# An attention input projection in ten parts of three rounded products, and the mLSTM's gates in one product

## The chip, the core and the metric

The kernel runs on one core of one Trainium2 chip. The core has a matrix engine (TensorE, PE in the profile; its weight loads are PEld), a vector engine (VectorE, DVE), a scalar engine (ScalarE, ACT), GpSimd (POOL) and SyncE (SP), which here issues DMA transfers. Each engine works through its own list of instructions in order; semaphores tie the lists together. Operands lie in SBUF, the products' sums in eight banks of PSUM. The metric is the device time of one execution, in microseconds (us), the median of several runs.

## The reference, cut to what matters

One step of a decoder layer for a prompt of 512 tokens and 8 decode sequences of 4 tokens, 544 rows of width 1024 in all. The normalised input h is multiplied by one wide matrix `w_in`; its columns feed two branches.

```python
z = h @ w_in + b_in
sizes = [M_WIDTH] * 4 + [M_HEADS, M_HEADS, A_WIDTH, 6 * KV_WIDTH, 3 * A_HEADS, D_MODEL, D_MODEL]
# mLSTM: q, k, v, o (1024 columns each), input and forget gates (4 columns each)
# attention: q (1024), six K/V blocks of 256 (compressed, selected, window), 3 x 16 branch gates
# q and the K halves are rotated (rope); each branch is then projected, gated from h, merged, projected out
```

All of it is float32. The change touches two pieces: the products for the 4 + 4 gate columns of the mLSTM, and those for the 2560 + 48 columns of attention. The rows of K and V that they give are also outputs (`p_cmp`, `p_slc`, `p_win` for the prompt and `s_cmp`, `s_slc`, `s_win` for the decode rows).

## The kernel before, in words

The program is a row of blocks: modulation, norm, mLSTM in, mLSTM prompt, mLSTM decode, mLSTM out, attention in, attention turn, compression, attention prompt, attention decode, branches, output projection, FFN. In each block every engine has a list written out by hand, and at a block's end all five engines meet at a barrier, so that a block lasts until the last of its lists is done, SyncE's list of DMA issues among them.

h lies in SBUF with its features on the partitions, as 8 k-tiles of 128 features by 544 rows (`h_fm`, `s.ht`). A ring of two buffers (`weights`, 8 k-tiles by 512 columns, 2 MB each) takes the chunks of `w_in`.

`block_mlstm_in` (from L531) makes 16 units of q and k, then the input gates and the forget gates as one product each (L651, four weight columns, 272 moving columns for each half of the rows), which ScalarE moves out with their biases (L713); TensorE waits for both (`fm_free`, `PAIRS + 18`) before it begins on v (L667).

`block_attention_in` (from L1299) goes over five chunks of 512 columns (two of q, three of K and V) and the 48 gate columns. For a chunk, `tm_units` (L268) multiplies each of the four prompt tiles of 128 rows with it: 8 k-tiles, each a float32 product of 128x128 by 128x512 (L277), which is issued as two records. The 32 decode rows follow in `dec_product` (L254): four k-tiles at a time beside each other in four groups of 32 output rows, which VectorE adds up (L262). VectorE moves each tile out with its bias (L1382) and rotates the first 16 of each 64 columns (L1392 to L1397). The gate columns come last (48 wide), then ScalarE's sigmoid (L1361), and SyncE writes the decode gates to memory for the next block.

SyncE's list in that block is, in order: the biases, the gate columns, the rope table, the copy of the window cache from memory to memory (8 x 508 rows of 2 KB, L1323), the compression weights in eight transfers of rows of 256 bytes (L1328), two small ones, the ring loads of chunks 2, 3 and 4 (L115, each once the buffer's last chunk is used), the stores of the new rows (L1337, L1345; the window's decode rows in eight small ones, L1342) and the decode gates (L1348). Chunks 0 and 1 are loaded in the block before.

The branches, the output projection and the FFN use split products: an operand x is rounded to the type fp32r by ScalarE (`high`), VectorE takes the rest x - high (`low`), and a float32 product becomes three of one record each, high by high, high by low and low by high (L218, L2447).

## Time and profile before

| | |
|---|---|
| time, median of 3 runs (range) | 2090.71 us (2081.10 to 2096.58) |
| the profiled execution | 2092.34 us, span 2090.7 us |
| mean granted clock of TensorE | 0.934 of 2.4 GHz |
| TensorE busy (weight loads) | 1924.4 us, 92% (1415.9 us, 68%) |
| VectorE, ScalarE, GpSimd busy | 829.8 us, 40%; 658.2 us, 31%; 104.2 us, 5% |
| DMA | 229.65 MB, mean 110 GB/s |

Read the shares as averages over stages with different limits. What a change in one stage is worth shows in that stage: which engine is never idle there, and what ends the waits. TensorE's busy time overlaps from product to product (a record's own duration is longer than the pace at which they follow each other), so the pace is read from the timeline, as the time of a run of records by their count. The attention input projection lies between 500 and 662 us of the span, the mLSTM's gates between 198 and 214.

### The profile page before, as it was taken

What the parts mean: (1) busy time and instruction counts of PE and PEld (TensorE: products, weight loads), DVE (VectorE), ACT (ScalarE), POOL (GpSimd) and SP (SyncE); (2) the same over time, 40 slices, a digit from 0 to 9 for tenths busy, and PEclk for the clock granted to TensorE, in tenths of its full rate; (3) what the DMA queues carried; (4) which work ended last, traced back from release to release, by engine and by line L of the source; (5) the groups of instructions that cost most, each with busy time, mean ns of one, the idle gap of its engine ahead of it and who ended that gap; (6) DMA issues with size and microseconds to landing.
All of it is one profiled execution on the core that took longest, in us unless ns stands there. A gap on an engine that the chain in (4) does not pass through costs nothing. (4 is left out here: it accounts for less than half of the span.)

```text
span 2090.7 us, 35686 instructions
## 1 busy us (share of the span) xinstructions
PE 1924.4 (92%) x13171; PEld 1415.9 (68%) x13171; DVE 829.8 (40%) x1915; ACT 658.2 (31%) x1448; POOL 104.2 (5%) x250
## 2 busy tenths in 40 slices
PE   5999978897999899999999999699999699999998
PEld 3776445453445655566777777499996499999676
DVE  2000235454221266653444444411115645454554
ACT  2011100032001366753443444311104345554433
POOL 0000000000000000002111110000000011121000
PEclk7999989998997599999999999699999799999999
DMA  8544110374611200016666664312223123323222
GB/s 288 175 161 163 40 42 16 109 262 164 209 62 43 70 20 1 2 40 191 192 188 187 195 194 128 100 61 81 81 81 116 41 82 93 87 80 101 84 81 81
DMA packets 189410, 229.65 MB, mean 110 GB/s; under 512 B 21639, under 2 KB 142412, under 8 KB 189011
## 3 DMA queue, kind: packets, MB, share of 16 engines
q1 hardware_dynamic: 180350, 198.92, 29.6%
q0 software_dynamic: 8960, 29.37, 4.5%
q8 instruction: 67, 1.10, 0.2%
q14 instruction: 33, 0.27, 0.0%
HBM read 212.72 MB, written 23.85 MB: 113 GB/s over the span
## 5 line engine op out<-in xcount | busy, mean ns | idle before, releaser
L218 PE MATMUL ps<-h_high,up_split_weights 128*128 128x272 f32 x1408 | 234.5, 289 | 6.5 <-DVE h_low L206 6.5
L218 PEld LDWEIGHTS ps<-h_high,up_split_weights 128*128 128x128 f32 x1408 | 199.5, 190 | 6.6 <-issue 6.6
L1537 PE MATMUL ps<-dc_segments_fm,cmp_w_sb 64*128 64x128 f32 x2048 | 147.1, 283 | 0.1
L218 PE MATMUL ps<-h_low,up_split_weights 128*128 128x272 f32 x704 | 146.5, 289 | 0.0
L277 PE MATMUL ps<-weights,h_fm 128*128 128x512 f32 x320 | 140.3, 599 | 3.2 <-DVEq L1367 1.8
L1537 PEld LDWEIGHTS ps<-dc_segments_fm,cmp_w_sb 64*128 64x128 f32 x2048 | 124.7, 187 | 20.9 <-issue 20.9
L2447 PE MATMUL ps<-ffn_out_split_weights,ffn_out_split_lhs 128*128 128x512 f32 x528 | 128.2, 402 | 1.5 <-DVE ffn_out_split_lhs L2514 1.5
L638 PE MATMUL ps<-h_fm,weights 128*128 128x272 f32 x512 | 124.2, 402 | 1.6 <-ACTq L696 1.6
L2447 PEld LDWEIGHTS ps<-ffn_out_split_weights,ffn_out_split_lhs 128*128 128x128 f32 x528 | 100.0, 191 | 35.4 <-issue 9.2
L1657 POOL DMA_DIRECT2D weights<-in_cache_cmp_kv x112 | 60.2, 537 | 1195.7 <-issue 1195.7
L638 PEld LDWEIGHTS ps<-h_fm,weights 128*128 128x128 f32 x512 | 98.0, 194 | 30.9 <-issue 7.6
L277 PEld LDWEIGHTS ps<-weights,h_fm 128*128 128x128 f32 x320 | 61.0, 192 | 81.9 <-issue 79.6
L218 PEld LDWEIGHTS ps<-h_low,up_split_weights 128*128 128x128 f32 x704 | 111.8, 190 | 0.0
L1775 ACT ACTIVATE prob<-ps,minus_max 128x31 f32<-128x31 f32 (+4 forms) x192 | 84.5, 447 | 62.4 <-DVE minus_max L1809 59.4
L1809 DVE TENSOR_REDUCE minus_max<-ps 128x1 f32<-128x31 f32 (+4 forms) x192 | 66.6, 385 | 62.6 <-PE ps L1729 62.3
L218 PE MATMUL ps<-h_high,branches_split_weights 128*128 128x272 f32 x512 | 89.4, 295 | 0.0
L1521 PE MATMUL ps<-ident_sb,weights 128*128 128x128 f32 x512 | 82.9, 287 | 3.2 <-ACTq L2072 2.1
L2080 ACT COPY k_turned<-ps 128x512 f32<-128x512 f32 x80 | 46.5, 585 | 117.9 <-PE ps L1968 117.8
L161 DVE TENSOR_TENSOR up_split_weights<-weights,up_split_weights 128x2048 fp32r<-128x2048 f32 x22 | 50.4, 2292 | 74.8 <-ACT up_split_weights L154 74.8
L218 PEld LDWEIGHTS ps<-h_high,branches_split_weights 128*128 128x128 f32 x512 | 74.4, 192 | 0.6
L1738 PE MATMUL ps<-ident_sb,prob 128*128 128x128 f32 (+1 forms) x384 | 64.4, 291 | 10.0 <-ACT prob_turned L1786 9.2
L154 ACT CAST up_split_weights<-weights 128x2048 fp32r<-128x2048 f32 x22 | 41.9, 1905 | 96.8 <-DMA weights<-in_w_up 81.2
(474 smaller groups left out, 3091.3 us busy)
## 6 DMA issues: line engine op xcount, KB each, us to landing
slc_pages<-in_cache_slc_kv SPq DMA_DIRECT2D x256, 128.0 KB, 2.2
weights<-in_cache_cmp_kv POOLq DMA_DIRECT2D x112, 256.0 KB, 3.7
weights<-in_w_in SPq DMA_DIRECT2D x13, 2048.0 KB, 7.7
weights<-in_w_up SPq DMA_DIRECT2D x44, 512.0 KB, 4.5
ada_rest_weights<-in_w_ada SPq DMA_DIRECT2D x16, 1024.0 KB, 7.4
mlstm_fm_then_residual<-in_state_C SPq DMA_DIRECT2D x8, 1024.0 KB, 6.2
out_s_C<-c_new SPq DMA_DIRECT2D x8, 1024.0 KB, 8.7
win_rows<-in_cache_win_kv SPq DMA_DIRECT2D x16, 512.0 KB, 3.6
```

The source lines that it names most:

```text
L161: dve.tensor_tensor(self.rounded[:, s, 1, :], raw, self.rounded[:, s, 0, :], ALU.subtract).then_inc(self.ready, 1)
L218: last = pe.matmul(out(half), a[:, k, c0:c0 + P], b[:, k, half * HALF:(half + 1) * HALF], start=k == 0 and n == 0, stop=k == KT - 1 and n ...
L277: last = pe.matmul(ps[0:rows(t), (at + t) % 5, 0:width], lhs[:, k, cols(t)], w[:, k, c0:c0 + width], start=k == 0, stop=k == ktiles - 1)
L638: last = pe.matmul(pair(u)[:, half], ring.view(c % 2)[:, k, P * j:P * (j + 1)], s.ht[:, k, half * HALF:(half + 1) * HALF], start=k == 0, s ...
L1521: last = pe.transpose(self.bank(v)[:, P * pg:P * (pg + 1)], source(first + pg)[:, 256 * kv + P * gp:256 * kv + P * (gp + 1)], self.s.ident[:])
L1537: last = pe.matmul(out[:, :, self.wide * h:self.wide * (h + 1)], s.w1[AD * o:AD * (o + 1), kv, at].rearrange("p a e -> p (a e)"), self.xt[ ...
L1657: eng.dma_start(pages[:, pg, :], cache[0, bass.ds(page, 1)].rearrange("o n x g d -> (o n) (x g d)")).then_inc(loaded, 16)
L1738: last = pe.transpose(s.ps[0:w, T_BANK(o), P * j:P * (j + 1)], held(n, o)[:, P * j:P * j + w], s.ident[:])
L1775: act.activation(held(n, o)[:, 0:keys(n)], s.ps[:, S_BANK(n, o), 0:keys(n)], ACT.Exp, bias=nmax[:, u % 16:u % 16 + 1], accum_out=sums[:, n ...
L1809: last = dve.tensor_reduce(nm, s.ps[:, S_BANK(n, o), 0:keys(n)], X, ALU.max, negate=True)
L2080: act.copy(kT[:, (v // 2) % 2, v % 2, :], s.ps[:, 6 + v % 2, :]).then_inc(k_moved, 1)
L2447: last = pe.matmul(s.ps[0:rows(t), t, :], x[:, k, cols(t)], w[:, k, :], start=k0 + k == 0 and term == 0, stop=k0 + k == ktiles - 1 and ter ...
```

## The change

Part one, in `block_mlstm_in`: the weight columns of the two gates are loaded into one array of 36 columns (input gates in 0 to 3, forget gates in 32 to 35, zeros between, by a memset of VectorE that SyncE waits for), and one product gives both; ScalarE then moves the two groups of rows out one after the other.

Part two, in `block_attention_in` and the two helpers that it needs: the prompt's rows are multiplied in split form. h is rounded into `attention_fm` (which was scratch here) and its rest is put in place of h; each chunk is worked as two parts of four k-tiles; ScalarE rounds a part into the place of `qT_prompt`, and VectorE puts the rest in place of the weights in the ring. A part's decode rows need the unsplit weights, so the decode product of a chunk is made before VectorE splits it. The gate columns are split as well, and their products stand before the tenth part. In the next block VectorE adds the two halves of h up again.

```diff
+def rounded_view(nc, name, shape):
+    n = 4
+    for size in shape[1:]:
+        n *= size
+    return nc.alloc_sbuf_tensor_at(name, shape, F32R, offset=nc.sbuf_base - n)
...
-        wg = sb("gate_weights", [P, KT, 2 * MH])
+        wg = sb("gate_weights", [P, KT, GATE_ROW + MH])
...
-            sp.dma_start(wg[:], matrix(w_in, O_MI, 2 * MH)).then_inc(small_in, 16)
+            sp.wait_ge(wg_zeroed, 1)
+            for n in range(2):
+                sp.dma_start(wg[:, :, GATE_ROW * n:GATE_ROW * n + MH], matrix(w_in, O_MI + MH * n, MH)).then_inc(small_in, 16)
...
-            pe.wait_ge(small_in, 48)
-            for n in range(2):
-                pe.wait_ge(fm_free, 17 + n)
-                for k in range(KT):
-                    for half in range(2):
-                        last = pe.matmul(pair(16 + n)[0:MH, half], wg[:, k, MH * n:MH * (n + 1)],
-                                         s.ht[:, k, half * HALF:(half + 1) * HALF], start=k == 0, stop=k == KT - 1)
-                last.then_inc(fm_done, 1)
+            pe.wait_ge(small_in, 64)
+            pe.wait_ge(fm_free, 17)
+            for k in range(KT):
+                for half in range(2):
+                    last = pe.matmul(pair(16)[0:GATE_ROW + MH, half], wg[:, k, :],
+                                     s.ht[:, k, half * HALF:(half + 1) * HALF], start=k == 0, stop=k == KT - 1)
...
+            act.wait_ge(fm_done, 17)
             for n in range(2):
-                act.wait_ge(fm_done, 17 + n)
-                last = act.activation(halves(s.gates[:, n, :]), pair(16 + n)[0:MH], ACT.Identity, bias=s.gate_bias[:, n:n + 1])
+                last = act.activation(halves(s.gates[:, n, :]), pair(16)[GATE_ROW * n:GATE_ROW * n + MH], ACT.Identity,
+                                      bias=s.gate_bias[:, n:n + 1])
                 last.then_inc(fm_free, 1)
...
+        high, low = s.hat_rounded[:, :, 0:SEQ], s.ht_rounded[:, :, 0:SEQ]
+        h = s.ht[:, :, 0:SEQ]
+        w_high = [s.qT_rounded[:, n] for n in range(2)]
+        tmp = s.kT[:].rearrange("p a b n -> p (a b n)").rearrange("p (k t h d) -> p k t h d", k=4, t=PT_, h=AH)
...
+        loads = lambda c: (ring.loaded[c % 2], 16 * (ring.uses[c % 2] + c // 2 + 1))
+        raw = lambda n: ring.view(n // 2 % 2)[:, HALF_K * (n % 2):HALF_K * (n % 2 + 1), :]
+        w_low = lambda n: ring.whole_rounded[:, KT * 256 * (n % 4):KT * 256 * (n % 4 + 1)].rearrange("p (k n) -> p k n", n=512)
+        DEC_BANK = lambda c: 4 + c % 2
...
-            for c in range(2, 5):
-                ring.load(sp, c % 2, matrix(w_in, O_AQ + 512 * c), after=(tm_done, TILES * (c - 1)))
+            for c in range(2, CHUNKS):
+                ring.load(sp, c % 2, matrix(w_in, O_AQ + 512 * c), after=(tile_done, PT_ * (c - 1)))
+            sp.wait_ge(gated, 1)
+            sp.dma_start(s.gate_scratch, s.branch_gates[0:DEC, PT_, :]).then_inc(s.gate_stored, 16)
...
-            sp.wait_ge(gated, 1)
-            sp.dma_start(s.gate_scratch, s.branch_gates[0:DEC, PT_, :]).then_inc(s.gate_stored, 16)
...
-            for c in range(5):
-                ring.await_load(pe, c % 2)
-                tm_units(pe, s.ht, ring.view(c % 2), s.ps, tm_free, tm_done, TILES * c)
-            pe.wait_ge(small_in, 48)
-            tm_units(pe, s.ht, wg, s.ps, tm_free, tm_done, TILES * 5, width=48)
+            def decode_rows(c):
+                pe.wait_ge(*loads(c))
+                if c >= 2:
+                    pe.wait_ge(dec_free, c - 1)
+                dec_product(pe, s.ps[:, DEC_BANK(c), :], s.ht, ring.view(c % 2), 0, KT, KT).then_inc(dec_done, 1)
+            def terms(n, t, k):
+                kt = HALF_K * (n % 2) + k
+                wh, wl = w_high[n % 2][:, k, :], w_low(n)[:, k, :]
+                for term, (x, w) in enumerate(((high, wh), (high, wl), (low, wh))):
+                    last = pe.matmul(s.ps[:, t, :], x[:, kt, cols(t)], w, start=kt == 0 and term == 0,
+                                     stop=kt == KT - 1 and term == 2)
+                return last
+            def part(n):
+                c, second = n // 2, n % 2
+                if n == 0:
+                    for k in range(HALF_K):
+                        pe.wait_ge(*((first_split, k + 1) if k < HALF_K - 1 else (w_split, 1)))
+                        pe.wait_ge(h_split, k + 1)
+                        for t in range(PT_):
+                            last = terms(n, t, k)
+                else:
+                    pe.wait_ge(w_split, n + 1)
+                    for t in range(PT_):
+                        if not second:
+                            pe.wait_ge(tile_free, PT_ * (c - 1) + t + 1)
+                        for k in range(HALF_K):
+                            if n == 1 and t == 0:
+                                pe.wait_ge(h_split, HALF_K + k + 1)
+                            last = terms(n, t, k)
+                        if second:
+                            last.then_inc(tile_done, 1)
+                if not second:
+                    last.then_inc(part_done, 1)
+            def gates():
+                pe.wait_ge(g_split, 1)
+                for t in range(PT_):
+                    for k in range(KT):
+                        for term, (x, w) in enumerate(((high, wg_high), (high, wg_low), (low, wg_high))):
+                            last = pe.matmul(s.ps[:, GATE_BANK, 48 * t:48 * (t + 1)], x[:, k, cols(t)], w[:, k, :],
+                                             start=k == 0 and term == 0, stop=k == KT - 1 and term == 2)
+                last.then_inc(gates_done, 1)
+                dec_product(pe, s.ps[:, GATE_DEC_BANK, :], s.ht, wg, 0, KT, KT, 48).then_inc(gates_done, 1)
+            decode_rows(0)
+            decode_rows(1)
+            for n in range(PARTS):
+                if n == PARTS - 1:
+                    gates()
+                part(n)
+                if n % 2 == 0 and 1 <= n // 2 < CHUNKS - 1:
+                    decode_rows(n // 2 + 1)
...
+            def cut(n):
+                act.wait_ge(*loads(n // 2))
+                if n >= 2:
+                    act.wait_ge(*((tile_done, PT_ * (n // 2)) if n % 2 else (part_done, n // 2)))
+                act.copy(w_high[n % 2], raw(n)).then_inc(w_cut, 1)
+            def cut_h(k):
+                act.copy(high[:, k, :], h[:, k, :]).then_inc(h_cut, 1)
+            act.wait_ge(*loads(0))
+            for k in range(HALF_K):
+                act.copy(w_high[0][:, k, :], raw(0)[:, k, :]).then_inc(first_cut if k < HALF_K - 1 else w_cut, 1)
+                cut_h(k)
+            cut(1)
+            for k in range(HALF_K, KT):
+                cut_h(k)
+            act.wait_ge(small_in, 48)
+            act.copy(wg_high[:], wg[:]).then_inc(g_cut, 1)
+            for n in range(2, PARTS):
+                cut(n)
+            act.wait_ge(gates_free, 2)
...
+            def rest(n):
+                dve.wait_ge(w_cut, n + 1)
+                dve.wait_ge(dec_done, n // 2 + 1)
+                dve.tensor_tensor(w_low(n), raw(n), w_high[n % 2], ALU.subtract).then_inc(w_split, 1)
+            def rest_h(k):
+                dve.wait_ge(h_cut, k + 1)
+                dve.tensor_tensor(low[:, k, :], h[:, k, :], high[:, k, :], ALU.subtract).then_inc(h_split, 1)
...
+            dve.wait_ge(dec_done, 1)
+            for k in range(HALF_K):
+                dve.wait_ge(*((first_cut, k + 1) if k < HALF_K - 1 else (w_cut, 1)))
+                dve.tensor_tensor(w_low(0)[:, k, :], raw(0)[:, k, :], w_high[0][:, k, :], ALU.subtract) \
+                    .then_inc(first_split if k < HALF_K - 1 else w_split, 1)
+                rest_h(k)
+            rest(1)
+            for k in range(HALF_K, KT):
+                rest_h(k)
+            dve.wait_ge(small_in, 48)
+            dve.wait_ge(g_cut, 1)
+            dve.tensor_tensor(wg_low[:], wg[:], wg_high[:], ALU.subtract).then_inc(g_split, 1)
+            evacuate_decode(0)
+            evacuate_decode(1)
+            for c in range(CHUNKS):
+                if c == CHUNKS - 1:
+                    dve.wait_ge(gates_done, 1)
+                    gate_bias = bias[:, WIDE:WIDE + 48].unsqueeze(1).to_broadcast([P, PT_, 48])
+                    dve.tensor_tensor(s.branch_gates[:, 0:PT_, :], s.ps[:, GATE_BANK, 0:PT_ * 48].rearrange("p (t n) -> p t n", t=PT_),
+                                      gate_bias, ALU.add).then_inc(gates_free, 1)
+                    dve.wait_ge(gates_done, 2)
+                    out = s.branch_gates[0:DEC, PT_, :]
+                    bank = s.ps[:, GATE_DEC_BANK, 0:48]
+                    sum_groups(dve, link, out, bank, dve.tensor_tensor(out, bank[0:DEC], bias[0:DEC, WIDE:WIDE + 48], ALU.add)) \
+                        .then_inc(gates_free, 1)
+                evacuate(c, 0)
+                if 2 * c + 2 < PARTS:
+                    rest(2 * c + 2)
+                for t in range(1, PT_):
+                    evacuate(c, t)
+                if 2 * c + 3 < PARTS:
+                    rest(2 * c + 3)
+                if 1 <= c < CHUNKS - 1:
+                    evacuate_decode(c + 1)
+                rotate_chunk(c)
...
+            for k in range(KT):
+                dve.tensor_tensor(s.ht[:, k, 0:SEQ], s.hat_rounded[:, k, 0:SEQ], s.ht_rounded[:, k, 0:SEQ], ALU.add)
```

The order of instructions moves at three places. Names: `h_fm` is h, `weights` the ring, `weights_rounded`, `qT_prompt_rounded`, `attention_fm_rounded` and `h_fm_rounded` are views of the same memory in the type fp32r, in which the rests of the weights, the rounded weights, the rounded h and the rest of h lie; `branch_gate_weights` are the 48 gate columns, `cmp_w_sb` the compression weights, `out_s_win<-in_cache_win_kv` the copy of the window cache; `ps` is PSUM.

SyncE in the attention block, from the copy of the window cache on. Before:

```order
L1323 DMA out_s_win<-in_cache_win_kv 8x16x16256
L1328 DMA cmp_w_sb<-in_cmp_w 64x16x64 x8
L1330 DMA position_rows<-in_cmp_pe 64x64
L1331 DMA cmp_w_sb<-in_cmp_w 64x2x64
L115 DMA weights<-in_w_in 128x8x512 x3
L1337 DMA out_p_cmp<-kv_prompt 128x4x512
L1345 DMA out_s_cmp<-kv_dec 32x512
L1337 DMA out_p_slc<-kv_prompt 128x4x512
L1345 DMA out_s_slc<-kv_dec 32x512
L1337 DMA out_p_win<-kv_prompt 128x4x512
L1342 DMA out_s_win<-kv_dec 4x512 x8
L1348 DMA gate_scratch<-branch_gates 32x48
```

and now:

```order
L1350 DMA out_s_win<-in_cache_win_kv 8x16x16256
L1355 DMA cmp_w_sb<-in_cmp_w 64x16x64 x8
L1357 DMA position_rows<-in_cmp_pe 64x64
L1358 DMA cmp_w_sb<-in_cmp_w 64x2x64
L124 DMA weights<-in_w_in 128x8x512 x3
L1362 DMA gate_scratch<-branch_gates 32x48
L1366 DMA out_p_cmp<-kv_prompt 128x4x512
L1374 DMA out_s_cmp<-kv_dec 32x512
L1366 DMA out_p_slc<-kv_prompt 128x4x512
L1374 DMA out_s_slc<-kv_dec 32x512
L1366 DMA out_p_win<-kv_prompt 128x4x512
L1371 DMA out_s_win<-kv_dec 4x512 x8
```

The three ring loads keep their place behind the compression weights. The decode gates are written first now, ahead of all new rows, and the window's rows come last.

TensorE in that block. Before, its last five rows (each chunk is such a pair of a row of prompt tiles and a row of decode rows, five pairs in all, and the gates are a sixth):

```order
L254 MATMUL ps<-weights,h_fm 32x512 x8
L277 MATMUL ps<-weights,h_fm 128x512 x32
L254 MATMUL ps<-weights,h_fm 32x512 x8
L277 MATMUL ps<-branch_gate_weights,h_fm 128x48 x32
L254 MATMUL ps<-branch_gate_weights,h_fm 32x48 x8
```

Now, around the decode rows of chunk 2 (the end of part 2 ahead of them, part 3 behind them):

```order
L1392 MATMUL ps<-qT_prompt_rounded,attention_fm_rounded 128x512
L1392 MATMUL ps<-weights_rounded,attention_fm_rounded 128x512
L1392 MATMUL ps<-qT_prompt_rounded,h_fm_rounded 128x512
L263 MATMUL ps<-weights,h_fm 32x512 x8
L1392 MATMUL ps<-qT_prompt_rounded,attention_fm_rounded 128x512
L1392 MATMUL ps<-weights_rounded,attention_fm_rounded 128x512
L1392 MATMUL ps<-qT_prompt_rounded,h_fm_rounded 128x512
```

The decode rows of chunk 2, the first user of that chunk, stand between the two parts of chunk 1. And at the end of the block, the last gate products, the decode rows' gates and the beginning of the tenth part:

```order
L1425 MATMUL ps<-branch_gate_high,attention_fm_rounded 128x48
L1425 MATMUL ps<-branch_gate_low,attention_fm_rounded 128x48
L1425 MATMUL ps<-branch_gate_high,h_fm_rounded 128x48
L263 MATMUL ps<-branch_gate_weights,h_fm 32x48 x8
L1392 MATMUL ps<-qT_prompt_rounded,attention_fm_rounded 128x512
L1392 MATMUL ps<-weights_rounded,attention_fm_rounded 128x512
L1392 MATMUL ps<-qT_prompt_rounded,h_fm_rounded 128x512
```

There are 96 of the gate products, in threes as here, and the gates stand ahead of the last part and no longer at the end.

## Rows read from the trace of the kernel before

**Rows 1.** Groups by line, TensorE: pieces, count; busy us, mean ns; idle before.

```profile
L277 PE MATMUL ps<-weights,h_fm 128*128 128x512 f32 x320 | 140.3, 599 | 3.2 <-DVEq L1367 1.8 <-DMA weights<-in_w_in 1.4
```

**Rows 2.** Timeline 480 to 700: start us, length us, what, count [idle before, releaser].

```profile
500.38 29.39 PE L277 MATMUL ps<-weights,h_fm 128*128 128x512 f32 x64 [1.81 <-DVEq L1367]
...
562.58 27.73 PE L277 MATMUL ps<-weights,h_fm 128*128 128x512 f32 x64 [1.44 <-DMA weights<-in_w_in]
```

**Rows 3.** Timeline of SyncE's DMA issues, 470 to 720.

```profile
503.06 49.15 SPq L1328 DMA_DIRECT2D cmp_w_sb<-in_cmp_w  x8
...
554.38 38.22 SPq L115 DMA_DIRECT2D weights<-in_w_in  x3
...
656.43 0.37 SPq L1337 DMA_DIRECT2D out_p_win<-kv_prompt  x1
656.85 4.44 SPq L1342 DMA_DIRECT2D out_s_win<-kv_dec  x8
661.54 0.32 SPq L1348 DMA_DIRECT2D gate_scratch<-branch_gates  x1
```

**Rows 4.** Windows: stretch, length, five engines' busy time, granted clock, DMA share, GB/s.

```profile
520.00:530.00 10.00, 10.00 (x27) 4.15 (x29) 0.89 (x2) 0.00 (x0) 0.00 (x0) 1.00 0.48 208
```

**Rows 5.** Timeline of TensorE, 640 to 700.

```profile
649.28 1.92 PE L254 MATMUL ps<-weights,h_fm 128*32 128x512 f32 x16
651.13 8.23 PE L277 MATMUL ps<-branch_gate_weights,h_fm 128*128 128x48 f32 x64
659.29 0.55 PE L254 MATMUL ps<-branch_gate_weights,h_fm 128*32 128x48 f32 x16
662.30 0.48 PE L1443 MATMUL ps<-ident_sb,position_rows 64*64 64x64 f32 x4 [2.46 <-PEq L1305]
```

**Rows 6.** Timeline of TensorE, 186 to 250, the mLSTM's gates.

```profile
188.70 7.58 PE L638 MATMUL ps<-h_fm,weights 128*128 128x272 f32 x32
...
197.95 14.83 PE L651 MATMUL ps<-h_fm,gate_weights 128*4 128x272 f32 x64
212.71 1.06 PE L345 MATMUL ps<-pick_rows,ada_rest_rows 128*128 128x9 f32 x8
213.63 20.85 PE L667 MATMUL ps<-weights,h_fm 128*128 128x512 f32 x48
```

**Rows 7.** Timeline of ScalarE, 186 to 250.

```profile
212.82 0.71 ACT L713 ACTIVATE gate_rows<-ps,gate_bias 4x544 f32<-4x544 f32 x1 [6.57 <-PE ps L651]
```

**Rows 8.** Timeline of TensorE, 1575 to 1640, the output projection.

```profile
1580.83 13.65 PE L2447 MATMUL ps<-mixer_out_split_weights,mixer_out_split_lhs 128*128 128x512 f32 x48 [2.41 <-DVE mixer_out_split_lhs L2514]
...
1608.10 11.40 PE L2447 MATMUL ps<-mixer_out_split_weights,mixer_out_split_lhs 128*128 128x512 f32 x48
1619.43 1.06 PE L254 MATMUL ps<-weights,mixed_fm 128*32 128x512 f32 x8
```

**Rows 9.** Timeline from 1936 on, TensorE, a decode product.

```profile
1935.05 1.94 PE L254 MATMUL ps<-weights,ffn_hidden_fm 128*32 128x512 f32 x8 [5.78 <-PEq L2584]
```

**Rows 10.** The page, DMA issues: count, KB each, us to landing.

```profile
weights<-in_w_in SPq DMA_DIRECT2D x13, 2048.0 KB, 7.7
```

**Rows 11.** Timeline of ScalarE, 1575 to 1640, a cut of weights.

```profile
1582.98 1.90 ACT L154 CAST mixer_out_split_weights<-weights 128x2048 fp32r<-128x2048 f32 x1
```

**Rows 12.** Timeline of VectorE, 1575 to 1640, the rest of a cut.

```profile
1584.91 2.29 DVE L161 TENSOR_TENSOR mixer_out_split_weights<-weights,mixer_out_split_weights 128x2048 fp32r<-128x2048 f32 x1 [0.52 <-ACT mixer_out_split_weights L154]
```

**Rows 13.** Timeline of VectorE, 495 to 665.

```profile
649.38 0.69 DVE L1382 TENSOR_TENSOR kv_prompt<-ps,attention_bias 128x512 f32<-128x512 f32 x1 [6.17 <-PE ps L277]
...
651.98 2.13 DVE L262 TENSOR_TENSOR kv_dec<-ps,kv_dec 32x512 f32<-32x512 f32 x3
```

**Rows 14.** Windows of L277 alone: length, TensorE and weight loads busy (count), clock.

```profile
657.00:657.50 0.50, 0.50 (x7) 0.50 (x6) 0.87 0.53 139
657.50:658.00 0.50, 0.50 (x4) 0.50 (x3) 0.50 0.92 348
```

**Rows 15.** Timeline of VectorE, 655 to 700, the next block.

```profile
685.57 0.15 DVE L1474 COPY pe_bias<-ps 64x2 f32<-64x2 f32 x1 [22.54 <-PE ps L1465]
```

More of the change, by code:

```diff
@@ L541, in block_mlstm_in @@
     COLUMNS, ROWS = 3, 4
+    GATE_ROW = 32
     with ExitStack() as ctx:
@@ L644, in _ @@
                     spread_rest(u // 2 - 1)
[L646 to L653 removed]
+            pe.wait_ge(small_in, 64)
[4 more added lines that the diff above has]
+                                     s.ht[:, k, half * HALF:(half + 1) * HALF], start=k == 0, stop=k == KT - 1)
+            last.then_inc(fm_done, 1)
             spread_rest(len(CHUNKS) - 1)
@@ L730, in _ @@
             dve.sem_inc(tm_free, V_BANKS)
+            dve.memset(wg[:], 0.0).then_inc(wg_zeroed, 1)
             dve.memset(s.va[:, :, :, MD:MD + 1], 1.0)
@@ new lines, in rest_h, with place @@
+            def rest_h(k):
+                dve.wait_ge(h_cut, k + 1)
+                dve.tensor_tensor(low[:, k, :], h[:, k, :], high[:, k, :], ALU.subtract).then_inc(h_split, 1)
+            def place(c, t):
+                r = rows(t)
+                if c < 2:
+                    return s.q_tm[0:r, t, 512 * c:512 * (c + 1)].rearrange("p (h g d) -> p g h d", g=2, h=R), \
+                        lambda ap: ap.rearrange("p (g h d) -> p g h d", g=2, h=R)
+                out = s.kv[0:r, t, 512 * (c - 2):512 * (c - 1)] if t < PT_ else s.kv_dec[:, 512 * (c - 2):512 * (c - 1)]
+                return out, lambda ap: ap
@@ new lines, in evacuate, with evacuate_decode @@
+            def evacuate(c, t):
+                dve.wait_ge(tile_done, PT_ * c + t + 1)
+                out, form = place(c, t)
+                dve.tensor_tensor(out, form(s.ps[:, t, :]), form(bias[:, 512 * c:512 * (c + 1)]), ALU.add).then_inc(tile_free, 1)
+            def evacuate_decode(c):
+                dve.wait_ge(dec_done, c + 1)
+                out, form = place(c, PT_)
+                bank = s.ps[:, DEC_BANK(c), :]
+                first = dve.tensor_tensor(out, form(bank[0:DEC]), form(bias[0:DEC, 512 * c:512 * (c + 1)]), ALU.add)
+                sum_groups(dve, link, out, bank, first, form).then_inc(dec_free, 1)
@@ L1397, in rotate, with rotate_chunk @@
                 return dve.tensor_tensor(x2, w[2], w[3], ALU.add)
-            for c in range(6):
-                for t in range(TILES):
-                    evacuate(c, t).then_inc(tm_free, 1)
-                dve.wait_ge(tm_free, TILES * (c + 2))
+            def rotate_chunk(c):
+                dve.wait_ge(tile_free, PT_ * (c + 1))
+                dve.wait_ge(dec_free, c + 1)
                 if c == 1:
@@ L1413, in _ @@
                     dve.wait_ge(kv_ready, c - 1)
-                elif c == 5:
-                    dve.tensor_copy(bias[0:1, 0:1], rope[0:1, 0, 0:1]).then_inc(gate_sum, 1)
+            dve.wait_ge(dec_done, 1)
[33 more added lines that the diff above has]
+                rotate_chunk(c)
+        for c in range(CHUNKS):
+            ring.uses[c % 2] += 1
 def block_attention_turn(nc, s):
```

43 lines of the change are left out of this document (19 added, 24 removed).

## The prediction

> **What bounds the kernel now.** I read the groups by line first. TensorE is busy for 92% of the span, and the products that the change rewrites are the 160 wide products of the attention input projection: each issues two records, and the 320 records are 140.3 us [rows 1]. The timeline of that stage shows them back to back, 64 records in 27.73 us, 0.433 us a record, 0.867 us a product, and one short wait: chunk 2 starts at 562.58, 1.44 us late, behind the DMA of its weights [rows 2]. So before the change TensorE bounds the stage, and the load of chunk 2 is only just in time.
>
> The queue of SyncE says why. It issues the eight loads of the compression weights from 503.06 for 49.15 us, behind the copy of the window cache from memory to memory, and only then, at 554.38, the load of chunk 2 [rows 3]. It waited for no engine there: the DMA engines moved 208 GB/s all the while [rows 4]. What TensorE does cannot bring that load forward. The reader should keep two numbers: the stage begins at 500.38, and the weights of chunk 2 are there at 562.58, 62.2 us later.
>
> At the end the narrow gate product runs to 659.84, and the next block starts TensorE at 662.30 [rows 5]; the last stores of SyncE, 656.43 to 661.86, lie beside the gate product [rows 3].
>
> **The mLSTM gates.** Today two products with four weight columns each issue 64 records in 14.83 us [rows 6]. One product with 36 columns issues 32. Time goes by the moving columns (0.232 us a record with four weight columns; 128 weight columns take 7.58 us for 32, 0.237 [rows 6]), so 7.41 us go. Something comes back: TensorE waits for both evacuations before its next product. Today only the second is left, from 212.82 for 0.71 us [rows 7], and TensorE goes on at 213.63 [rows 6]. After it, two evacuations follow the product, 0.71 us more. Net -6.70 us, on TensorE's path. It could be 0 if the wide weights cost more, and no more than 7.41. The memset and the second small load stand at the block's start, and their product at its end: nothing.
>
> **The rounded products.** Each wide product becomes three of one record. The output projection has this very form, 128x128 against 128x512, in parts of 48: from 1608.10 to 1619.43 one part takes 11.33 us, 0.236 us a record, at 2.4 GHz [rows 8]. Ten parts are 113 us against 137 us today (160 times 0.867, less the drain that overlaps): some 24 us of TensorE's work go. The page "TensorE: Matmul & The Clock Gate", section "Back-to-back issue gap", gives a stream of 512 columns at full clock as 512/2.4 plus 2.5 ns, 216 ns; by it the seven parts that count below would be 6.7 us shorter and the result 2093.7. The row decides, since it is of the same form.
>
> **Why the 24 us do not arrive.** TensorE now does the decode rows of chunks 0 and 1, and then parts 0, 1 and 2, before it waits for chunk 2 (the decode rows of chunk 2 stand ahead of part 3 in its queue). That work is two decode products of 1.92 us each [rows 5], twice that at 1.2 GHz [rows 9], and three parts of 11.33 to 13.65 us [rows 8]: it ends between 538 and 545. The weights land at 562.58 as before, because SyncE's list ahead of that load is unchanged. TensorE stands idle for 18 to 24 us, and part 3, whose operands are in place, is stuck behind the waiting decode product. The cutting of h and of the first weights is hidden in that idle time too, unless it costs over 18 us. So I sum from 562.58, in the times of the trace:
>
> - decode rows of chunk 2, at 1.2 GHz after the idle time: twice the 1.94 us that eight records took there [rows 9], 3.88: to 566.46.
> - part 3, started at 1.2 GHz: 13.65, as the first part of the output projection [rows 8]: to 580.11.
> - parts 4 to 8, 5 times 11.33: to 636.76. The decode rows of chunks 3 and 4, 1.92 each [rows 5]: to 640.60.
> - The loads of chunks 3 and 4 are issued when parts 3 and 5 are done and are needed one part, 11.33 us, later; such a load takes 7.7 us [rows 10]: nothing. If that cover went, some 3 us each.
> - Cutting a part takes ScalarE 1.90 us [rows 11] and VectorE 2.29 us [rows 12], plus at most four evacuations of 0.69 us [rows 13] ahead of it: 7 us in a part of 11.33: nothing.
> - the gate product: 96 rounded products of 48 columns, a form that the trace does not have. The nearest row is today's 64 records of 48 columns, 8.23 us [rows 5]. They ran at 2.4 GHz until about 657.4 and then at 1.2 GHz [rows 14]: 6.27 us of one and 1.96 us of the other make 0.113 us a record at the full clock and 0.227 us at half. I take the fall as early as there: 55 records in 6.27 us, 41 at 0.227, together 15.6 us. The ends are 10.8 (no fall) and 21.8 us (half from the start). With 0.55 us for the decode gates [rows 5]: to 656.75. The same page, section "LDWEIGHTS", has a load of 128 columns as 128/1.2 = 107 ns; by it 96 would be 10.3 us and the result 2095.1, but it leaves out the fall that the row shows.
> - part 9, begun at 1.2 GHz: 13.65 again (11.33 if the clock holds): to 670.40.
> - the end, which is new. The last chunk's window rows are stored after the last part now, with no gate product beside them: one evacuation, 0.69 us [rows 13]; from the last decode sum, 654.11 [rows 13], to the issue of the store, 656.43 [rows 3], is the rotation, 2.32 us; the nine stores, 656.43 to 661.29, 4.86 us of SyncE [rows 3]; and from SyncE's last issue to TensorE's start 0.44 us [rows 3, 5]. 8.31 us: to 678.71.
>
> Today that moment is 662.30, so the stage becomes 16.4 us longer. The eight additions that restore h in the turn block, under 0.7 us each, 5.6 us in all, lie in a stretch in which VectorE waits 22.54 us for TensorE [rows 15]: nothing. The rows of the compressed and selected branches are stored later, beside part 9, and nobody waits for them in this block.
>
> **The sum.** -6.70 + 16.4 = +9.7 us on the profiled execution's 2092.34, which stands 1.63 us above the median of 2090.71: 2102.0 there, **2100.4** as a median. That is 0.5% slower, inside the 1% (20.9 us) that a measurement of this kernel can tell.
>
> **The rivals.**
>
> The clock holds (20%). The rounded gate products keep TensorE at 2.4 GHz: 4.8 us less for them and 2.3 for part 9, 2093.3. For it: the decode products and parts around them run at the full clock. Against it: the only narrow product in the trace lost the clock [rows 14].
>
> The load is in time (5%). If the load of chunk 2 were there when part 2 ends, at about 541.5, then the decode rows at 1.92 and part 3 at 11.33 would end at 554.8 and not at 580.1: 25.4 us less, 2075.0. For it: only that TensorE asks earlier. Against it: the load was issued with no engine to wait for, at the end of a queue of transfers [rows 3, 4].
>
> Narrow rounded products cost double (9%), the way to clearly slower. If a rounded product of 48 columns takes the time of the two records that a product issues today, there are 192 such times: 55 in 6.27 us and 137 at 0.227 make 37.4 us, 21.8 more, 2122.2. It passes 1% slower when the mean of the 96 passes 0.28 us, against 0.16 in my sum. For it: no rounded product under 272 columns stands in the trace. Against it: those of 272 and 512 columns issue one record each.
>
> The gates of the mLSTM give nothing (3%): the wider weights cost what the second product did, 2107.1. Against it: four columns and 128 pass at one pace now.
>
> **How the numbers follow.** My forecast has the other 63%. Its bounds, 10.8 to 21.8 us for the gates, are 2095.6 to 2106.6. With the clock that holds at 2093.3 and the spread of the runs, 2081 to 2097, about its median, the range is 2087 to 2111; left out are the load in time and the double price. Faster by over 1% (under 2069.8) takes the load in time, a clock that holds and more: 3%. Slower by over 1% (over 2111.6): the double price, and a little of the forecast's own upper end: 11%. The rest, 86%, is within 1%.
>
> **What would show it.** In the profile after: TensorE idle for some 20 us in the middle of the projection, ended by the DMA of the weights and followed by a decode product at 1.2 GHz; the load of chunk 2 issued some 54 us after the block's start, as now; parts of 11.3 us; the narrow gate products at 0.11 us, then 0.23; the granted clock at half in part 9; the block's end on SyncE's row stores; 32 records in place of 64 for the mLSTM gates. I am wrong if there is no wait at chunk 2, or if the eight stores lie beside other work.

## The result, and the profile after

| | before | after |
|---|---|---|
| median of 20 runs each (range) | 2088.09 us (2079.89 to 2096.58) | 2093.98 us (2084.84 to 2096.70) |
| ratio, with its 95% interval | | 1.0028 (1.0015 to 1.0041): +5.8 us (3.1 to 8.6) |
| profiled execution; granted clock | 2092.34 us; 0.934 | 2089.60 us; 0.932 |

The kernel is 0.3% slower. The sum on the path had been +9.7 us; the forecast of 2100.4 lies 12.3 us above this median of before, which is 2.6 us under the median of three runs that it was added to. The two profiled executions stand the other way round, by 2.7 us, so this pair alone cannot be read as the change; more profiles below say which part of it can.

**The mLSTM's gates**, in the timelines of TensorE and ScalarE of the kernel after (start, length, instruction, [idle before, releaser]):

```profile
195.84 7.53 PE L663 MATMUL ps<-h_fm,gate_weights 128*36 128x272 f32 x32
203.30 1.06 PE L354 MATMUL ps<-pick_rows,ada_rest_rows 128*128 128x9 f32 x8
204.96 20.87 PE L679 MATMUL ps<-weights,h_fm 128*128 128x512 f32 x48 [0.60 <-ACT gate_rows L725]
```

```profile
203.47 1.44 ACT L725 ACTIVATE gate_rows<-ps,gate_bias 4x544 f32<-4x544 f32 x2 [6.90 <-PE ps L663]
```

Against [rows 6, 7]: 32 records in place of 64, at the same pace, then two evacuations one after the other before TensorE goes on to v. From the gates' start to v: 15.68 us before, 9.12 now, 6.56 less.

**The attention projection**, TensorE in the kernel after. The groups of the stretch first (count | busy, mean ns | idle before), then its timeline:

```profile
L1392 PE MATMUL ps<-qT_prompt_rounded,attention_fm_rounded 128*128 128x512 f32 x160 | 64.7, 404 | 0.0
L263 PE MATMUL ps<-weights,h_fm 128*32 128x512 f32 x80 | 12.8, 783 | 26.4 <-DMA weights<-in_w_in 24.7 <-PEq L2929 1.7
```

```profile
490.75 5.34 PE L263 MATMUL ps<-weights,h_fm 128*32 128x512 f32 x32 [1.66 <-PEq L2929]
...
529.30 0.40 PE L1392 MATMUL ps<-qT_prompt_rounded,h_fm_rounded 128*128 128x512 f32 x1
554.42 3.64 PE L263 MATMUL ps<-weights,h_fm 128*32 128x512 f32 x16 [24.72 <-DMA weights<-in_w_in]
557.99 0.80 PE L1392 MATMUL ps<-qT_prompt_rounded,attention_fm_rounded 128*128 128x512 f32 x1
...
645.41 0.39 PE L1425 MATMUL ps<-branch_gate_high,h_fm_rounded 128*128 128x48 f32 x1
645.73 0.55 PE L263 MATMUL ps<-branch_gate_weights,h_fm 128*32 128x48 f32 x16
...
659.54 0.40 PE L1392 MATMUL ps<-qT_prompt_rounded,h_fm_rounded 128*128 128x512 f32 x1
668.20 0.48 PE L1599 MATMUL ps<-ident_sb,position_rows 64*64 64x64 f32 x4 [8.26 <-PEq L1322]
```

The 160 products of two records, 140.3 us [rows 1], are 480 products of one record now (three groups of 160; one stands here). Their work is shorter, and one hole of 24.72 us takes the place of the wait of 1.44 us in [rows 2]. It ends with the DMA of chunk 2's weights. SyncE's issues in the kernel after say why:

```profile
492.21 0.86 SPq L1350 DMA_DIRECT2D out_s_win<-in_cache_win_kv  x1
493.12 51.21 SPq L1355 DMA_DIRECT2D cmp_w_sb<-in_cmp_w  x8
...
546.52 48.12 SPq L124 DMA_DIRECT2D weights<-in_w_in  x3
...
662.99 0.37 SPq L1366 DMA_DIRECT2D out_p_win<-kv_prompt  x1
663.40 4.26 SPq L1371 DMA_DIRECT2D out_s_win<-kv_dec  x8
```

The list ahead of the load is about as long as in [rows 3] (the eight small loads take 51.21 us, against 49.15), and the stores of the window rows lie uncovered at the end, where TensorE waits 8.26 us in place of 2.46 [rows 5]. The windows of the same profile (stretch, length, TensorE busy (count), granted clock, DMA share, GB/s):

```profile
529.70:554.42 24.72, 0.00 (x1) 0.54 0.83 208
554.42:558.00 3.58, 3.58 (x17) 0.50 0.00 0
629.50:634.00 4.50, 4.50 (x42) 1.00 0.00 0
634.00:636.00 2.00, 2.00 (x12) 0.56 0.00 0
646.00:650.00 4.00, 4.00 (x25) 0.50 0.22 81
652.00:660.00 8.00, 7.94 (x35) 1.00 0.42 147
```

After the hole the clock stands at 1.2 GHz (0.50). It falls there again 4.6 us into the narrow gate products and stays down until some 5 us into part 9, which takes 13.7. The stage, here always from its first product to the first product of the next block, took 177.45 us against 161.92.

**What nobody had forecast** lies in the next blocks. The compression's products, before and after:

```profile
693.90 10.51 PE L1537 MATMUL ps<-pc_segments_fm,cmp_w_sb 64*128 64x64 f32 x96
```

```profile
697.90 5.58 PE L1695 MATMUL ps<-pc_segments_fm,cmp_w_sb 64*128 64x64 f32 x96
```

The instructions are the same, at half clock in one execution and at full clock in the other. From the first turn (the transposition that opens the next block) to the first hidden product (the first that reads `pc_hidden`, behind these 96) it is 44.45 us before and 37.62 after, 6.83 less. With -6.56 and +15.53 that makes +2.1, so it hides most of the loss in this pair; the executions differ by -2.7, and the other 4.9 us lie in other stages and are not explained. Whether the compression's clock belongs to the change, the experiments had to say.

### The profile page after: what moved, and what is told of

Same layout as the page of the kernel before. It is cut to its first block and busy times, and to the rows that moved or that the text cites. A ratio compares the mean times of both kernels' runs of the same rounds, so it can differ in the third digit from the quotient of the medians.

```text
span 2088.0 us, 36083 instructions
## 1 busy us (share of the span) xinstructions
PE 1890.1 (91%) x13331; PEld 1445.9 (69%) x13331; DVE 861.7 (41%) x1942; ACT 682.2 (33%) x1470; POOL 104.5 (5%) x250
## 5 line engine op out<-in xcount | busy, mean ns | idle before, releaser
L1734 DVE COPY dc_segments_fm<-ps 128x512 f32<-128x512 f32 x64 | 44.3, 692 | 70.4 <-PE ps L1679 69.5
L1679 PEld LDWEIGHTS ps<-ident_sb,weights 128*128 128x128 f32 x512 | 60.5, 149 | 16.8 <-issue 5.6
```

The costliest lines, as they stand in the source:

```text
L1679: last = pe.transpose(self.bank(v)[:, P * pg:P * (pg + 1)], source(first + pg)[:, 256 * kv + P * gp:256 * kv + P * (gp + 1)], self.s.ident[:])
L1734: copy(self.xt[:, u % 2, :, gp, at:at + per], self.bank(v).rearrange("p (s n) -> p n s", n=STRIDE)).then_inc(done, 1)
```

## The experiments

Theory: the change costs what its own two places show, and the hole at chunk 2 comes from the copy of the window cache, which stands ahead of the loads and which nobody waits for. Rivals: another wait is behind it; the clock of the compression belongs to the change.

**One part alone (e1).** The kernel before with only the hunks of the change in `block_mlstm_in`.

```diff
-        wg = sb("gate_weights", [P, KT, 2 * MH])
+        wg = sb("gate_weights", [P, KT, GATE_ROW + MH])
...
```

> Part one of the change alone: the mLSTM gates as one product, the attention projection as it was before. Theory A (the prediction's, and what the pair of traces shows): the stretch from the last tile of the mLSTM's projection to the first product of v shrinks from 15.7 us to 9.1 us, nothing takes it back, so 6.6 us less than before (2081.5 against 2088.1, a ratio near 0.997). Rival B: the time is taken back later in that stage, because something else sets its end; no change, ratio 1.000. In either case the attention projection has the lines of before (about 162 us from its first product to the first product of the next block), and the products L537 x96 of the compression are at half clock (about 10.5 us for 96) if their clock hangs on the attention projection as it was written before, or take 5.6 us in some executions if it is chance.

Measured: ratio 0.9953 (0.9931 to 0.9975), -9.8 us (-14.4 to -5.2). From the gates to v its profile has 9.11 us. So the 6.6 us are kept; rival B falls. Its compression (L1537 in the kernel before, L1542 here) ran at half clock.

```profile
194.91 7.53 PE L654 MATMUL ps<-h_fm,gate_weights 128*36 128x272 f32 x32
202.37 1.06 PE L345 MATMUL ps<-pick_rows,ada_rest_rows 128*128 128x9 f32 x8
204.02 20.87 PE L670 MATMUL ps<-weights,h_fm 128*128 128x512 f32 x48 [0.60 <-ACT gate_rows L716]
```

**The copy moved (e2).**

```diff
-            sp.dma_start(a["s_win"][0, :, 0:WIN - NT].rearrange("b w x g d -> b w (x g d)"),
-                         a["cache_win_kv"][0, :, NT:WIN].rearrange("b w x g d -> b w (x g d)")).then_inc(s.new_stored, 16)
             for odd in range(2):
...
                 ring.load(sp, c % 2, matrix(w_in, O_AQ + 512 * c), after=(tile_done, PT_ * (c - 1)))
+            sp.dma_start(a["s_win"][0, :, 0:WIN - NT].rearrange("b w x g d -> b w (x g d)"),
+                         a["cache_win_kv"][0, :, NT:WIN].rearrange("b w x g d -> b w (x g d)")).then_inc(s.new_stored, 16)
```

> The changed kernel with one thing moved: the copy of the sliding window's cache, which stands ahead of the loads of the weights in SyncE's list, is issued behind the loads of chunks 2 to 4. Theory A: the copy alone makes the load of chunk 2 late (63.7 us after the start of the stage); without it the weights are there before TensorE asks for them, the idle time of 24.7 us ahead of chunk 2's decode rows and about 2 us of products at half clock behind it go, and the stage takes about 151 us in place of 177.5: 26.7 us less than the changed kernel, a ratio near 0.990 to the kernel before. Rival B: another wait takes its place, the rounding and splitting of chunk 2 on ScalarE and VectorE or the loads of chunks 3 and 4 behind the copy's rows in the queues; then less than 10 us of it is won, ratio above 0.998. Rival C: the copy, which now moves later, holds up the stores of the rows or the loads of the next block, and idle time of 10 us or more stands between the projection and the compression.

Measured: ratio 0.9868 (0.9836 to 0.9901); stage 150.41 us, 27.0 less than the changed kernel's mean of 177.40 (four profiles, below). SyncE's issues, then TensorE at chunk 2:

```profile
491.06 13.11 SPq L1353 DMA_DIRECT2D cmp_w_sb<-in_cmp_w  x8
...
517.44 49.02 SPq L124 DMA_DIRECT2D weights<-in_w_in  x3
566.50 0.80 SPq L1359 DMA_DIRECT2D out_s_win<-in_cache_win_kv  x1
```

```profile
528.48 1.92 PE L263 MATMUL ps<-weights,h_fm 128*32 128x512 f32 x16
530.33 0.50 PE L1392 MATMUL ps<-qT_prompt_rounded,attention_fm_rounded 128*128 128x512 f32 x1
```

Behind the copy the eight small issues took 51.21 us; without it 13.11. The decode rows of chunk 2 follow part 2 with no idle time and at full clock. The copy alone made the hole; rival B falls, and so does rival C: the wait ahead of the next block is 8.23 us, as in the changed kernel.

**The gates behind the tenth part (e3), and both moves (e4).**

```diff
             for n in range(PARTS):
-                if n == PARTS - 1:
-                    gates()
                 part(n)
                 if n % 2 == 0 and 1 <= n // 2 < CHUNKS - 1:
                     decode_rows(n // 2 + 1)
+            gates()
```

(VectorE's evacuation of the gates and SyncE's store of them move to the ends of their lists in the same way.)

> The changed kernel with the products of the branch gates moved behind the tenth part. Theory A: the 16 us of gates then cover the evacuation of the tenth part, its rotation, the store of p_win and the window rows, so that the wait ahead of the next block falls from 8.3 us to about 2.5 us as before, and the tenth part, which no longer stands behind the thin products, is at the full clock and 2.3 us shorter: 8 us less than the changed kernel, about 2 us less than the kernel before (ratio 0.999). Rival B: the tail does not shrink, because the turn waits for the gates' own evacuation or store in place of the window rows; within 2 us of the changed kernel (ratio 1.002). On the compression: if its clock hangs on how long TensorE stands idle ahead of the next block, this kernel, with a short idle time, has the products x96 at half clock (about 10.5 us) as the kernel before has; if it is chance or hangs on something else, it may have them in 5.6 us as the changed kernel has.

> Both moves together in the changed kernel: the copy of the window's cache behind the loads, and the branch gates behind the tenth part. Theory A: the two gains lie at different places and add up, 26.7 and 8 us, so about 34.7 us less than the changed kernel: a stage of about 143 us, a ratio near 0.986 to the kernel before, the fastest of all. Rival B: with both, the copy meets the stores of the last parts and the window rows wait for it; then no more than the gain of the better move alone, ratio about 0.990. Rival C: if the compression is at half clock behind a short idle time and at full clock behind a long one, 5 to 7 us of the second gain is given back there.

Measured: e3 0.9996 (0.9971 to 1.0020), stage 170.17 us, 7.2 less than after; e4 0.9849 (0.9816 to 0.9882), 2057.66 us, stage 143.02, 34.4 less. The wait ahead of the turn is short again, in e3 as in e4 (e4's row):

```profile
633.50 0.48 PE L1597 MATMUL ps<-ident_sb,position_rows 64*64 64x64 f32 x4 [2.29 <-PEq L1322]
```

The gains add up, and e4 beats both kernels, by 31.5 us (24.7 to 38.4) against before. The compression ran at full clock in e3 and e4 behind a short wait too, so the length of that wait doesn't decide its clock.

**The other part alone, and repeats.** The kernel before with all hunks but those in `block_mlstm_in` (e5, e12), the kernel before three times more (e6, e8, e11) and the changed one three times (e7, e9, e10), unedited.

> Part two of the change alone: the attention projection in ten parts as three products, the mLSTM's gates as they were before. Theory A (the parts add up, and the compression's clock is chance): from the first product of the stage to the first product of the next block about 177.5 us in place of 161.9, the mLSTM's gates 15.7 us as before, the time 9 to 16 us above before, ratio 1.004 to 1.008. Theory B (the compression's clock hangs on the projection in three products, as the profiles of four such kernels at full clock and of two others at half clock suggest): the block of turns and compression takes 43 us in place of 50 in this profile too, and the time is 5 to 9 us above before, ratio 1.0025 to 1.0045.

> The kernel before once more, for a second profile of it. If the clock of the compression is chance of the execution, the block from the first turn to the first product of the prompt's attention takes 43 us here or 50 us as in the first profile; if it belongs to the projection as written before, 50 us again. The first 42 us, up to the first turn of the normed rows, should take 38.8 to 40.5 us as in the five other kernels if the 42.15 us of the first profile were chance.

> The changed kernel once more, for a second profile of it. If the clock of the compression belongs to the projection in three products, the block of turns and compression takes 43 us again and x96 of its products 5.6 us; if it is chance, 50 us are as likely. The stage itself should repeat to within 1 us: 177.5 us with 24.7 us of idle time ahead of chunk 2.

> The kernel before a third time. The same as for its second profile: 50 us from the first turn to the prompt's attention in every execution if the clock there belongs to the kernel, a mixture of 43 and 50 us if it is chance.

> The changed kernel a third time. So far the compression (from the first turn to the first hidden product) took 37.6 us in both profiles of it, and 44.45 us in all of the kernel before. Theory A: the clock there falls out by chance in each execution, and the share of full-clock executions of the changed kernel is below one; a 44.4 here would show it. Theory B: it belongs to the changed kernel; 37.6 again. The stage itself 177 us in both.

> The changed kernel a fourth time, for the same question: 37.6 us from the first turn to the first hidden product if the clock there belongs to the kernel, 44.4 in some executions if it is chance.

> The kernel before a fourth time. Its stage took 161.9, 166.0 and 165.3 us: the load of chunk 2 landed 62.2, 64.2 and 63.9 us after the start of the stage, and where TensorE stood idle above 3 us for it the products behind came back at half clock, 1.7 us more. Expected: a landing between 62 and 64.5 us, and by it a stage of 162 or of about 165.5 us, nothing between; the compression 44.45 us if its clock belongs to the kernel, 37.6 if it is chance.

> Part two of the change alone, once more (ten parts as three products, the mLSTM's gates as before). Its first profile had the compression at half clock (44.45 us), though its projection is that of the changed kernel, which had it at full clock twice. If that is chance of the execution, 37.6 us is possible here; if the mLSTM's gates of the change are what brings the full clock, 44.45 us again.

e5 was timed at 1.0066 (1.0043 to 1.0088), +13.8 us (9.0 to 18.3). The profiles, in us:

| kernel | idle at chunk 2 | stage | turn to first hidden product |
|---|---|---|---|
| before | 1.44; 3.48; 3.13; 2.56 | 161.92; 165.95; 165.29; 164.07 | 44.45; 44.45; 44.45; 42.00 |
| after | 24.72; 24.41; 25.07; 24.98 | 177.45; 177.01; 177.55; 177.60 | 37.62; 37.67; 37.52; 37.50 |
| e1 | 1.49 | 162.03 | 44.44 |
| e5, e12 | 23.80; 24.53 | 175.23; 177.29 | 44.45; 37.64 |

Two things follow. The first profile of the kernel before, on which the prediction rests, had the shortest wait at chunk 2 of the four. After the waits of 3.48 us (e6) and 3.13 us (e8), the products behind ran partly at half clock as well. Here are e6 and, for comparison, e11 and the kernel before cut behind the projection (c1, below):

```profile
553.26 1.92 PE L254 MATMUL ps<-weights,h_fm 128*32 128x512 f32 x16
558.66 29.43 PE L277 MATMUL ps<-weights,h_fm 128*128 128x512 f32 x64 [3.48 <-DMA weights<-in_w_in]
...
559.47 27.73 PE L277 MATMUL ps<-weights,h_fm 128*128 128x512 f32 x64 [2.56 <-DMA weights<-in_w_in]
...
559.46 29.43 PE L277 MATMUL ps<-weights,h_fm 128*128 128x512 f32 x64 [2.75 <-DMA weights<-in_w_in]
```

The expectation that there is nothing between 162 and 165.5 us was wrong: e11 waited 2.56 us, kept the clock (64 records in 27.73 us) and took 164.07, of which 1.1 us is its gate products (9.28 us, against 8.23 in the first profile). In c1, behind a wait of 2.75 us, the 64 records took 29.43.

And the compression's clock is fixed by neither half of the change. With the gates alone (e1) it was at half, and e5 and e12, which are one program, came out as

```profile
705.84 10.51 PE L1690 MATMUL ps<-pc_segments_fm,cmp_w_sb 64*128 64x64 f32 x96
```

```profile
705.02 5.58 PE L1690 MATMUL ps<-pc_segments_fm,cmp_w_sb 64*128 64x64 f32 x96
```

The granted clock was 0.50 in the first and 1.00 in the second.

**Cut programs (c1 to c4).** Both kernels, ended behind the projection or behind the compression, to time those stretches without the rest.

```diff
                         block_compress_prompt(nc, s)
+                        finish(nc, [(s.new_stored, 224), (s.gate_rows_in, 256)])
+                        return
```

> The kernel before, ended behind the attention projection; all that follows is left out. It serves as the base for the changed kernel cut at the same place: about 665 us (the first 662 us of the span and the last stores).

> The changed kernel, ended behind the attention projection; all that follows is left out. By the terms of the profiles, the stage +13.1 us (177.4 against 164.3, means of four executions each) and the gates of the mLSTM -6.6, it should be 6.5 us slower than the kernel before cut at the same place, between 4 and 9; by the sum of the prediction +9.7.

> The kernel before, ended behind the prompt's compression; all that follows is left out. Some 47 us more than cut behind the projection if the compression has half the clock in timed executions as in profiled ones (44.45 us and its end), some 40 us if it has the full clock.

> The changed kernel, ended behind the prompt's compression; all that follows is left out. Theory A (the gain of 6.3 us in the compression belongs to the changed kernel in timed executions too): 0 to 1 us slower than the kernel before cut at the same place. Theory B (timed executions fall out alike in both kernels there): 6.5 us slower, as behind the projection.

| five runs each | before | after | after less before |
|---|---|---|---|
| to the projection: mean (median) | 663.92 (666.55) | 669.72 (669.19) | +5.8 (+2.6) |
| to the compression: mean (median) | 707.91 (709.52) | 710.19 (709.49) | +2.3 (0.0) |

To the projection the difference fits the terms' +6.5, but the runs of one kernel spread over 8 us, and five of each can't tell it from the prediction's +9.7. From there to the end of the compression the kernel before took 44.0 us more (means), between the 47 and the 40 that c3's expectation gives for half and full clock, and the changed one 40.5. So the difference shrinks by 3.5 us (2.6 by the medians), between theory A's 6.3 and theory B's 0. The five runs don't settle it: those of c3 lie between 699.32 and 713.00 us, and without its two longest (712.25 and 713.00) the difference to the compression is +5.4. But c3's profile has the kernel before at full clock there, in its own instructions:

```profile
686.39 5.58 PE L1537 MATMUL ps<-pc_segments_fm,cmp_w_sb 64*128 64x64 f32 x96
```

So both kernels can have both clocks, and in the profiles they had the full one in unequal shares: in 1 of 6 with the projection as before, in 9 of 10 with the new one. The turn and the compression issue the same products in both kernels; what differs is when that stretch begins, what TensorE did ahead of it, and VectorE's eight additions at its start. The Trainium skill, on the page "TensorE: Matmul & The Clock Gate", in "Part 1: The HAM clock gate", says that the watch on TensorE's activity is free-running and isn't reset when a kernel starts, so that the moment of a change depends on where in it the first product falls. The two outcomes of one program, 10.51 us in e5 and 5.58 in e12, are compatible with that, and no run here shows the watch itself. Why the shares are so unequal stays open.

## Why the prediction came out as it did

The direction, the place and the mechanism held; the size was 3.9 us too large on the path (+9.7 against +5.8). The step that failed is a term of the sum, the stage's **+16.4 us**: by the means of four profiles each it is +13.1. Its parts, in the prediction's order, against the kernel after:

| step | predicted | measured |
|---|---|---|
| mLSTM's gates | -6.70 | -6.56 |
| weights of chunk 2, from the stage's start | 62.2 | 63.67 (idle 24.7; forecast 18 to 24) |
| decode rows of chunk 2, at half clock | 3.88 | 3.57 |
| parts 3 and 4 | 24.98 | 22.99 |
| decode rows and parts 5 to 8 | 49.16 | 48.58 |
| 96 gate products | 15.6 | 16.17 |
| decode gates, part 9 | 14.20 | 14.21 |
| the end | 8.31 | 8.26 |
| the stage after | 178.3 | 177.45 |
| the stage before | 161.92 | 161.92 to 165.95, mean 164.31 |

The stage after was right to 0.9 us, mainly through two errors of opposite sign, and that is luck: the weights landed 1.5 us later, and part 3 was back at full clock after 1.3 us (three products of 0.80, 0.63 and 0.46 us), not after the output projection's slow start [rows 8]. What was off most is the number that was subtracted from it. The prediction called the 1.44 us at chunk 2 "only just in time" and subtracted a stage of 161.92 us as if it were the kernel's; the mean of four executions is 164.31, and the first was the shortest of them (c3, the kernel before cut further on, has 163.99; e1, with the same projection, 162.03). With means, the stage is +13.1 and the sum +6.5, against 5.8 measured (3.1 to 8.6). The same sum can be made for the other kernels, timed by themselves: the stage of their profiles less 164.31, and -6.6 where the gates are changed.

| kernel | by the terms | measured |
|---|---|---|
| e1 | -6.6 | -9.8 (-14.4 to -5.2) |
| e5 | +12.0 | +13.8 (9.0 to 18.3) |
| e3 | -0.7 | -0.8 (-6.1 to 4.2) |
| e2 | -20.5 | -27.6 (-34.3 to -20.7) |
| e4 | -27.9 | -31.5 (-38.4 to -24.7) |

The compression's clock, a gain of up to 6.3 us, isn't in these sums. After, e1, e3, e4 and e5 lie in their intervals without it; e2's -20.5 lies just outside, and with the gain it would be -26.8.

The timed runs alone don't prove this account. With the prediction's 161.92 and a gain of 3 to 5 us in the compression, all six kernels would fit too (e1, whose projection is unchanged, without the gain). That the stage before is longer than 161.92 is read from the profiles, and so is the compression's gain. Both in full, at the shares of the profiles (1 of 6 and 9 of 10, about 4.6 us), would make +1.9, below the measured interval, so the timed executions have less of one of them. Of which, no run here says; how much of the gain they have is what the cut programs left open.

Two smaller readings of the prediction were off. The 137 us for the old products were some 1.5 us low (five chunks of 27.73 us [rows 2] make 138.7, and they overlap by less than 0.1 us each); the sum doesn't use them. And a difference inside 1% could be told after all: with 20 runs each, 5.8 us stands clear of zero.

- **What bounds the kernel**: right. The hole is where it was put, its end is the load, and SyncE's list sets the load (e2). That the 24 us of TensorE's saving don't arrive was right, and e2 gives them back: the rival in which the load is in time didn't happen here, and its price of 25.4 us is near the 27.0 that e2 won.
- **The pace of the rounded products**: 96 of them begin from 582.84 to 604.98, 0.233 us each (0.236 forecast). The Trainium skill's formula for the gap of a single product at full clock ("TensorE: Matmul & The Clock Gate", "Back-to-back issue gap") gives 216 ns for 512 columns, 7% under it, and the 131 ns that the section has for a sustained stream is further off; the row was the better guide.
- **The narrow products**: one record each, so the rival of double cost fell. They went 41 at 0.112 us (granted clock 1.00) and the rest at about 0.21 (0.50); the forecast had 55 at 0.113 and 41 at 0.227. Two errors that cancel to 0.6 us. The rival in which the clock holds fell too, and so did the one in which the mLSTM's gates give nothing (-6.56).
- **The end**: right to 0.05 us, and e3 shows that its cover was lost by the order: with the gates behind part 9 it is 2.28 us.
- **Costed at nothing**: the eight additions that restore h, 4.89 us, lie in a wait of VectorE's, which is 17.72 us long now in place of [rows 15]. The loads of chunks 3 and 4 made nobody wait. Right.
- **The clock behind the stage** was left out of account: the prediction took every block behind the projection as unchanged. In the first pair this hid most of the loss.

## What to carry to other kernels

A stage made faster asks for its inputs earlier, and a list that is served in order gives them no earlier: look in that list for transfers that nobody waits for yet and that stand ahead of the load, and move them behind it before the arithmetic is made cheaper (27 us here). A stage with a wait near zero has no single length; take it from several profiles before a difference of a few microseconds is read from it. And put thin products where they cover something: here the clock fell during them and stayed down for 5 us of the part behind, and moving them to the end was worth 7.2 us of the stage (e3).

## What the runs showed of the hardware

- A copy from memory to memory slowed the issue of what was queued behind it by much: the same eight transfers took SyncE 51.21 us behind it and 13.11 us without it (e2). The DMA engines moved 208 GB/s in the hole.
- The same list of 64x64 products ran at 5.58 or at 10.51 us for 96, in the same program (e5, e12), by the clock that it met (0.50 or 1.00): 5 us between two executions, in one line.
- Behind idle times of 2.51 us (c3) and 2.56 us (e11) 64 records took 27.73 us; behind 2.75 (c1), 3.13 (e8) and 3.48 us (e6) they took 29.43.
